# A hybrid decoder layer on 8 cores: constant rows spread by TensorE, split closing norms, regrouped score matmuls and reordered loads

### What does this kernel compute?

```python
def _post(x, f, gate, g, b):
    return _layer_norm(ALPHA * x + gate * f, g, b)

# shift, scale, gate (twice) from silu(c) @ w_ada + b_ada
h = _modulate(x, shift1, scale1)                  # LN without parameters, * (1 + scale) + shift
q, k, v, u, gv = _project(h, w_in, pos, sgu_g, sgu_b)    # rotary on q, k; gelu on u; gelu and LN on gv
a = sliding_window_attention(q, k, v, sinks)      # window 128, 8 heads, 2 kv heads, one sink per head
s = u * (tril(W_s) @ gv + b_s)                    # per chunk of 128 rows
x = _post(x, concat(a, s) @ w_o, gate1, ln1_g, ln1_b)
h = _modulate(x, shift2, scale2)
x = _post(x, (silu(h @ w_gate) * (h @ w_up)) @ w_down, gate2, ln2_g, ln2_b)
```

### What does the change do?

The broadcasts of four constant rows (`sgu_gb`, two rows of `lnv`, `gate1`) to 128 partitions no longer go by DMA: four rows land in four partitions, `spread` multiplies them by a selector on TensorE, and ScalarE copies the result out (`copy_vector`). Input tile 3 is loaded after the second piece of `w_in` has landed. `w_o` is loaded ahead of chunks 4 and 5 of `w_ada`, the samples' gating weights later; chunks 4 and 5 (`gate1`) are worked on in iteration 3, into four different banks. In `scores` the key matmuls of both kv heads come first and the mask matmuls behind them, and the next tile's `transpose_x` stands ahead of `scores`. `close_mixer` goes by halves of 512 columns as the output projection's halves finish. `w_down` comes in two pieces, the first of 14 tiles, and one piece of `w_up` is loaded earlier. At a turn of groups two loads of the next inputs come ahead of the store and the residual load, and the closing norm of the last tile is cut into parts with a `gated` between them. The very last tile's `down`, norm and store go by halves.

```diff
-ADA_IN = {2: (4, 5), 3: (6,), 4: (7,), 5: (8,), 6: (9,), 12: (10,), 13: (11,)}
+ADA_IN = {4: (6,), 5: (7,), 6: (8,), 10: (9,), 12: (10,), 13: (11,)}
+GATE_IN = 3
...
-        WD = [(0, 5), (5, 14), (14, NF)]
+        WD = [(0, 14), (14, NF)]
...
+        trl = WA.take(256, BF16).rearrange("p (g t) -> p g t", g=2)
+        vrow = WA.take(D)[0:4, :]
+        vsel = WA.take(512)[0:4, :].rearrange("p (v n) -> p v n", v=4)
...
+        def gate_banks(c):
+            return {4: (5, 4), 5: (2, 3)}.get(c, (7, 5))
...
+            e.dma_start(out=vrow[0:3, :], in_=vecs[0:3, :]).then_inc(d_row, 16)
+            e.dma_start(out=vrow[3:4, :], in_=b_gate[0:1, :]).then_inc(d_row, 16)
...
             e.wait_ge(d_win[0], 16)
             load_x(2)
-            e.dma_start(out=sgu_gb, in_=vecs[0:1, :].broadcast_to([128, D])).then_inc(d_sgu, 16)
+            e.wait_ge(d_win[1], 16)
             load_x(3)
-            e.dma_start(out=gate1[:], in_=b_gate[0:1, :].broadcast_to([128, D])).then_inc(d_bg1, 16)
-            for i in range(2):
-                e.dma_start(out=lnv[:, i, :], in_=vecs[1 + i:2 + i, :].broadcast_to([128, D])).then_inc(d_ln, 16)
...
+                nxt = GROUPS[g + 1] if g + 1 < NG else []
+                for q in nxt[0:2]:
+                    if q != 3:
+                        load_xa(q)
                 if g:
                     store_y(qs[0] - 1)
                     load_res(qs[1])
-                nxt = GROUPS[g + 1] if g + 1 < NG else []
-                for q in nxt:
-                    if q != 3:
-                        load_xa(q)
+                for q in nxt[2:]:
+                    load_xa(q)
                 for q in qs[:-1]:
                     store_y(q)
                     if q + 2 < NQ:
                         load_res(q + 2)
-            store_y(NQ - 1)
+            for half in range(2):
+                c = slice(half * 512, (half + 1) * 512)
+                e.wait_ge(s_y, NQ + half)
+                e.dma_start(out=y_dst(NQ - 1)[:, c], in_=res[(NQ - 1) % 2][:, c]).then_inc(d_y[(NQ - 1) % 2], 16)
...
             e.dma_start(out=wsT_sb, in_=wsT[0]).then_inc(d_wsT, 16)
-            e.dma_start(out=wsTs_sb, in_=wsT[1]).then_inc(d_wsT, 16)
             e.dma_start(out=trl, in_=trilT.rearrange("g p t -> p g t")).then_inc(d_trl, 16)
             e.dma_start(out=ind, in_=hind).then_inc(d_ind, 16)
+            e.dma_start(out=w_o_sb, in_=w_o.rearrange("(k p) n -> p k n", p=128)).then_inc(d_wo, 16)
             terms_x(1)
             load_ada(4)
             load_ada(5)
-            e.dma_start(out=w_o_sb, in_=w_o.rearrange("(k p) n -> p k n", p=128)).then_inc(d_wo, 16)
             terms_x(2)
             load_ada(6)
+            e.dma_start(out=wsTs_sb, in_=wsT[1]).then_inc(d_wsTs, 16)
...
-                if p == 3:
+                if p == 4:
                     load_ada(7)
                     load_ada(8)
-                if p in (4, 5, 6):
-                    load_ada(p + 5)
+                if p in (5, 6, 7):
+                    load_ada(p + 4)
...
+                if p == NPOS + 1:
+                    e.wait_ge(s_txr, NQ)
+                    load_piece(wub, w_up, 1, d_wub)
                 if mixed(a):
                     terms_close(a)
                     x1_gain(a)
             e.wait_ge(d_x1[0], x1_stored(15)[1])
             e.wait_ge(d_x1[1], x1_stored(16)[1])
-            load_piece(wub, w_up, 1, d_wub)
             load_piece(wgb, w_gate, 2, d_wgb)
             load_piece(wub, w_up, 2, d_wub)
-            e.wait_ge(s_wo, NQ)
-            for n in (1, 2):
-                load_down(*WD[n], d_wd[n])
+            e.wait_ge(s_wo, 2 * NQ)
+            load_down(*WD[1], d_wd[1])
...
-                for grp, b in ((1, 7), (0, 5)):
-                    if grp == 1:
-                        e.wait_ge(s_ada, ADA_NO[c - 1] - c % 2)
-                    else:
-                        e.wait_ge(s_ada, ADA_NO[c - 1])
-                        e.wait_ge(s_gl, p)
+                e.wait_ge(s_sTe, 1)
+                for n, grp in enumerate((1, 0)):
+                    if c // 2 == 5:
+                        e.wait_ge(s_ada, ADA_NO[c - 1] - (c % 2 if n == 0 else 0))
+                        if n:
+                            e.wait_ge(s_gl, p)
                     for k in range(8):
-                        ins = e.matmul(out=bank(b), lhsT=siluTe[:, grp, k, :], rhs=wa[:, k, :], start=(k == 0), stop=(k == 7))
+                        ins = e.matmul(out=bank(gate_banks(c)[n]), lhsT=siluTe[:, grp, k, :], rhs=wa[:, k, :],
+                                       start=(k == 0), stop=(k == 7))
                     ins.then_inc(s_adamm, 1)
...
+            def mask(b, mk):
                 return e.matmul(out=b, lhsT=ident[:], rhs=mask_sb[:, mk, :].unsqueeze(1).broadcast_to([128, 4, 128]),
                                 start=False, stop=True)
...
-                        queries = qkT[r, t % 2, 0:512]
-                        masked_scores(bank(1 + 2 * kvh), qkT[r, (t - 1) % 2, 512:640], queries, 0 if t == 1 else 1)
-                        ins = masked_scores(bank(2 + 2 * kvh), qkT[r, t % 2, 512:640], queries, 2)
-                    ins.then_inc(s_sc, 1)
+                    for n in range(2):
+                        e.matmul(out=bank(1 + 2 * kvh + n), lhsT=qkT[r, (t - 1 + n) % 2, 512:640], rhs=qkT[r, t % 2, 0:512],
+                                 start=True, stop=False)
+                for kvh in range(2):
+                    mask(bank(1 + 2 * kvh), 0 if t == 1 else 1)
+                    mask(bank(2 + 2 * kvh), 2).then_inc(s_sc, 1)
...
                     for k in range(8):
                         ins = e.matmul(out=bank(6 + half), lhsT=mixcatT[:, k, :], rhs=w_o_sb[:, k, half * 512:(half + 1) * 512],
                                        start=(k == 0), stop=(k == 7))
-                ins.then_inc(s_wo, 1)
...
+                    ins.then_inc(s_wo, 1)
...
+                if q == NQ - 1:
+                    for half in range(2):
+                        for f in range(NF):
+                            ins = e.matmul(out=bank(b + half), lhsT=hidT[:, f, t * 128:(t + 1) * 128],
+                                           rhs=wd_sb[:, f, half * 512:(half + 1) * 512], start=(f == 0), stop=(f == NF - 1))
+                        ins.then_inc(s_dn, 1)
+                    return
...
+            def spread(v):
+                if v == 0:
+                    e.wait_ge(s_vsel, 1)
+                    e.wait_ge(d_row, 32)
+                    e.wait_ge(s_ada, ADA_NO[3])
+                else:
+                    e.wait_ge(s_vec, v)
+                for half in range(2):
+                    ins = e.matmul(out=bank(2 + half), lhsT=vsel[:, v, :], rhs=vrow[:, half * 512:(half + 1) * 512],
+                                   start=True, stop=True)
+                ins.then_inc(s_vm, 1)
...
+            spread(0)
+            spread(1)
...
+                if p == 1:
+                    spread(2)
+                    spread(3)
+                    e.wait_ge(s_vec, 4)
                 if p - 1 in PREP:
                     transpose_h2(PREP[p - 1])
+                if p == GATE_IN:
+                    e.wait_ge(s_ex, 2 * (p - 1))
+                    ada_gate(4, p)
+                    ada_gate(5, p)
+                    e.wait_ge(s_ada, ADA_NO[5])
...
                 if late:
                     transpose_mix(p - 1)
+                if p + 1 < NPOS:
+                    transpose_x(p + 1)
                 if early:
                     scores(p)
-                if p + 1 < NPOS:
-                    transpose_x(p + 1)
...
+            def copy_vector(v):
+                e.wait_ge(s_vm, v + 1)
+                e.copy(out=(sgu_gb, lnv[:, 0, :], lnv[:, 1, :], gate1[:])[v], in_=bank(2, 2)).then_inc(s_vec, 1)
...
-                m = p
-                f_ = bank(6, 2)
-                xt = x1s[m % 2]
-                e.wait_ge(s_wo, m)
-                if p == 1:
-                    e.wait_ge(s_ada, ADA_NO[5])
-                own.done(e.tensor_tensor(out=f_, in0=f_, in1=(gate_s if p == SMP else gate1)[:], op=ALU.mult))
-                own.settle()
-                if m > 2:
-                    e.wait_ge(d_x1[m % 2], 16 * ((m - 1) // 2))
-                e.scalar_tensor_tensor(out=xt, in0=xb(p), scalar=ALPHA, in1=f_, op0=ALU.mult, op1=ALU.add).then_inc(s_txr, 1)
-                e.wait_ge(s_txr, m)
-                if m > 1:
-                    e.wait_ge(s_rs, m - 1)
-                stats_a(xt, st, mv, s_mv)
+                xt = x1s[p % 2]
+                for half in range(2):
+                    c = slice(half * 512, (half + 1) * 512)
+                    f_ = bank(6 + half)
+                    e.wait_ge(s_wo, 2 * p - 1 + half)
+                    if p == 1:
+                        e.wait_ge(s_ada, ADA_NO[5])
+                    own.done(e.tensor_tensor(out=f_, in0=f_, in1=(gate_s if p == SMP else gate1)[:, c], op=ALU.mult))
+                    own.settle()
```

(140 more changed lines are left out.)

9 lines of the change are left out of this document (4 added, 5 removed).

### What does the profiler show before the change?

One profiled execution on the slowest core, in us unless ns is written; L12 is line 12 of the kernel. 1 busy time (PEld: TensorE's weight loads), 2 busy tenths in 40 slices (PEclk: granted clock), 3 DMA queues, 4 the chain that ended last, 5 costly groups with the idle time before them and its releaser, 6 DMA issues.

```text
span 937.4 us, 15236 instructions; the slowest of 8 cores (926.7 to 937.4 us)
## 1 busy us (share of the span) xinstructions
PE 798.6 (85%) x5145; PEld 437.9 (47%) x5145; DVE 421.0 (45%) x861; ACT 337.2 (36%) x588; POOL 242.1 (26%) x349
## 2 busy tenths in 40 slices
PE   0228889988899978799698999899989998999895
PEld 0113344544444434456344654465446544654772
DVE  4214365656665655334145335433453254316415
ACT  2125467787777777424101420142013201310110
POOL 2322257566576655441000000000000000000000
PEclk9998899999999989799989999999999999999998
DMA  9999997931249981449913001300130013001101
GB/s 155 154 209 183 150 169 142 167 103 49 84 106 182 209 154 53 101 125 191 165 47 135 23 1 45 135 24 2 45 134 24 1 45 134 2 1 68 69 1 45
DMA packets 49549, 89.90 MB, mean 96 GB/s; under 512 B 10033, under 2 KB 30225, under 8 KB 49442
## 3 DMA queue, kind: packets, MB, share of 16 engines
q0 software_dynamic: 34144, 37.49, 29.1%
q1 hardware_dynamic: 15330, 51.45, 16.7%
HBM read 108.07 MB, written 20.32 MB: 137 GB/s over the span
## 4 chain that ended last, share of the span: by engine, by line
PE 54%; DMA 16%; DVE 12%; issue 6%; POOL 4%; ACT 3%; SPq 2%; another core or an unknown queue 1%; DVEq 0%; POOLq 0%; ACTq 0%
PE ps L907 17%; PE ps L888 11%; PE ps L892 11%; DMA W<-w_in 5%; DMA W<-w_down 5%; PE ps L849 4%; PE ps L704 3%; DVE st L1191 2%; DMA RX<-xp 2%; PE ps L678 2%; DVE ps L1358 1%; DVE RX L1362 1%; PE ps L753 1%; PE ps L754 1%
## 5 line engine op out<-in xcount | busy, mean ns | idle before, releaser
L1176 ACT ACTIVATE sg<-ps 128x384 f32<-128x384 f32 (+1 forms) x132 | 61.6, 470 | 346.4 <-PE ps L888 346.3
L907 PE MATMUL ps<-W,RH 128*128 128x512 bf16 x748 | 164.4, 382 | 11.1 <-DMA W<-w_down 11.1
L1375 DVE TENSOR_TENSOR RH<-sg,ps 128x384 bf16<-128x384 f32 (+1 forms) x132 | 69.5, 531 | 176.8 <-PE ps L892 141.4
L704 PE MATMUL ps<-W,RH 128*128 128x512 bf16 (+1 forms) x552 | 122.1, 373 | 20.7 <-DMA W<-w_in 12.8
L907 PEld LDWEIGHTS ps<-W,RH 128*128 128x128 bf16 x748 | 73.4, 98 | 100.4 <-issue 14.3
L888 PE MATMUL ps<-RH,WA 128*128 128x384 bf16 (+1 forms) x528 | 95.7, 326 | 18.5 <-DVE RH L1375 18.5
L892 PE MATMUL ps<-RH,WA 128*128 128x384 bf16 (+1 forms) x528 | 96.0, 327 | 0.0
L888 PE MATMUL ps<-RH,RX 128*128 128x384 bf16 (+1 forms) x528 | 91.9, 317 | 0.0
L892 PE MATMUL ps<-RH,RX 128*128 128x384 bf16 (+1 forms) x528 | 91.9, 317 | 0.0
L704 PEld LDWEIGHTS ps<-W,RH 128*128 128x128 bf16 x552 | 53.7, 102 | 74.3 <-issue 33.7
L520 POOL TENSOR_SCALAR rsP<-mvP 128x1 f32<-128x1 f32 x17 | 3.8, 221 | 320.3 <-DVE mvP L1193 320.3
(11 more groups left out here) (155 smaller groups left out, 970.0 us busy)
## 6 DMA issues: line engine op xcount, KB each, us to landing
RX<-w_ada POOLq DMA_DIRECT2D x12, 1024.0 KB, 27.8
RR<-x1d SPq DMA_DIRECT2D x24, 512.0 KB, 3.6
x1d<-RX SPq DMA_DIRECT2D x17, 512.0 KB, 4.2
yp<-RR SPq DMA_DIRECT2D x16, 512.0 KB, 2.7
RX<-xp SPq DMA_DIRECT2D x12, 512.0 KB, 8.2
xa<-x1d SPq DMA_DIRECT2D x10, 512.0 KB, 5.4
WA<-w_gate POOLq DMA_DIRECT2D x1, 2816.0 KB, 26.5
WA<-w_up POOLq DMA_DIRECT2D x1, 2816.0 KB, 33.9
```

The lines of the kernel that those rows point to most:

```text
L704: ins = e.matmul(out=out[:, 0:w], lhsT=hT[:, k, :], rhs=w_in_sb[:, k, c0:c0 + w], start=(k == 0), stop=(k == 7))
L907: ins = e.matmul(out=bank(b + half), lhsT=hidT[:, f, t * 128:(t + 1) * 128], rhs=wd_sb[:, f, half * 512:(half + 1) * 512], start=(f == 0), ...
L1176: e.activation(out=sg[:, (f % 2) * 384:(f % 2) * 384 + N], in_=bank(2 * (f % 2))[:, 0:N], func=AF.Silu).then_inc(s_si, 1)
L1375: e.tensor_tensor(out=hidT[:, f, 0:N], in0=sg[:, (f % 2) * 384:(f % 2) * 384 + N], in1=bank(2 * (f % 2) + 1)[:, 0:N], op=ALU.mult).then_in ...
```

### How fast was the old version?

| | before |
|---|---|
| time, median of 3 (lowest, highest) | 934.84 us (933.72, 935.72) |
| the profiled execution's own time, and its span | 938.91 us, 937.4 us |
| spans of the 8 cores | 926.7 to 937.4 us |
| granted TensorE clock, by core | 0.961 to 0.977 |
| TensorE matmul busy | 798.6 us (85%) |
| VectorE, ScalarE, GpSimd busy | 421.0, 337.2, 242.1 us |
| TensorE busy and idle in 0 to 60 us | 8.16, 51.84 us |
| TensorE busy in 180 to 280 us (mixer, steady) | 89.49 of 100 us |
| TensorE busy in 420 to 500 us (first `down`) | 68.84 of 80 us |
| TensorE busy in 860 to 937.4 us | 62.72 of 77.4 us |
| mean busy share of the DMA engines, first 140 us | 1.0 and over |

### What was expected?

TensorE, busy 85% of the span, was taken to set the pace from 70 us on, the DMA engines before that. Gains of 10 + 11 + 10 + 5 + 1 + 3 = 40 us took 935 to 895 us, range 880 to 912.

### What happened to the run time?

The edit saved 4.9% of the run time.

The changed kernel takes 889.58 us, median of 4 runs (888.7 to 891.5), beside 935.28 us (933.72 to 937.71) for the kernel before on the same chip: a ratio of 0.951, 95% interval 0.949 to 0.954, or 45.7 us less. The profiles are of the slowest core, 937.4 us long before (core 1) and 889.1 us after (core 4).

A forecast was written before the change was run, and what follows sets the result against it.

The forecast's parts named there:

- the turns: Turns between groups: loads ahead of the store and the split norm save 10 us of TensorE's 18.5 us wait for gated.
- the scores: Mixer iterations: six of eight score matmuls could gain 0.09 us each, 0.5 us in each of 17 iterations, 5 us counted.
- the start: Kernel start: 10 us from w_in, 5 us from input tiles, against 5 us for spreading the rows; net 10 us.
- w_down: First down: the 11.1 us wait for w_down goes, as 14 tiles are asked for before the mixer ends; 11 us.
- the tail: Kernel end, where VectorE and GpSimd work alone: halves, the first done beforehand, and centring during GpSimd's part, 3 us less.
- strongest counter-case: gate1's chunks and spreads stall first iterations by 25 us, w_down's earlier transfers delay loads 20 us: about 940 us; slower 0.03.
- w_in's second piece: Start: it needs 22.2 us while broadcasts and input tiles share the DMA engines, about 12 without them; 10 us less.
- The spreads and copies: Start: eight 512-column f32 matmuls on TensorE and four ScalarE copies in a chain, 5 us of it on the path.
- Late input tiles: Up to about 140 us, where input tiles arrive late: relief of the DMA engines gives 5 us more.
- Halves of `close_mixer` and the transposes ahead of the scores: Mixer: the order of transposes and the halves of close_mixer give at most another 1 us.

### Why the prediction held, and which of its terms did not

Predicted were 895 us in a range of 880 to 912; measured 889.6 us, so 45.7 us less than before where 40 were forecast. That the total came so close is in part luck: the turns and the scores were put too low, the start and `w_down` too high, and the misses partly cancel. By like points of the two traces, which lie 48.3 us apart, the start gave 3.0 us (forecast 10), the mixer behind it 10.2 (5 for the scores and 1 for the rest), the earlier `w_down` 13.1 less the 6.6 lost ahead of the first `down` (11), the turns between groups 26.1 (10) and the tail 2.4 (3).

**Main cause.** The largest part of the gain is at the turns between groups of the feed-forward stage, where TensorE waited for gated products (the products of gate and up that VectorE hands it) and then ran slowly. From the first group's `down` to the last's it took 453.8 us before and 414.6 us after, 39.2 us less, with TensorE never idle in it after. Of that, 13.1 us are the first `down` itself, which stood 11.1 us for `w_down` before and took 41.8 us instead of 28.7. The rest, 26.1 us, is the turns. With the turn's old order of loads and the old order of the closing norm both put back the kernel took 913.5 us, and the stretch 438.0 us instead of 414.6, so 23.4 of the 26.1 us are shown for these two. The remaining 2.7 us are between two cores' traces and were not isolated.

**The turns were forecast at 10 us: mechanism right, size wrong by more than half.** The forecast took the 18.5 us for which TensorE waited on the gated products and gave back 10. Nearly all of these waits went. Idle time was only part of the price: before, after waits of 3.05 and 3.26 us the next block of eight matmuls took 2.56 and 2.72 us instead of 1.46, as the granted clock went to the lower of its two levels (0.50 from 608 to 612.5 us, behind the second of these waits). A wait of 5.73 us in the kernel with the old loads cost 8.2 us of its group. The Trainium skill's page "TensorE: Matmul & The Clock Gate", section "What's actually happening", gives 1.2 GHz for the held-back clock and 2.4 GHz for the full one. The trace agrees with the ratio of two: granted clock 0.50 in that stretch, 1.00 in the stretch without gaps.

**Which of the two edits carried the turns** the forecast left open. The order of loads decides: with it alone put back the kernel took 921.3 us, 31.7 more, of which up to 5 us may be the difference between sets of runs; the stretch of the turns took 448.2 us instead of 414.6. SyncE works through its list in order, and the load of the next input stood behind a store that waits for VectorE's last pass of the norm and behind a residual load that waits for that store. When that input came, VectorE had stood 7.87 us in its statistics, with the gated products that TensorE needs behind them. The split norm, put back alone, cost 10.8 us (8.5 in the trace of the stretch). But with the old loads the split norm is a loss: 921.3 us with it, 913.5 without, because the norm cut into parts ends later, and the store and the load behind it go out later with it: by 1.5 us at the first turn. Besides, that load took 5.8 us instead of 4.3, which is not explained.

**w_down: forecast 11 us; the wait went, but about half of the gain was paid back.** The wait of 11.1 us did go, and with the slow matmuls behind it 13.1 us. The forecast named, as part of its strongest counter-case, that the earlier transfer might hold up others, and left it out of the sum; this is the step that it had wrong. The input of tile 3, issued at 396.5 us, was there at 411.6; VectorE stood 7.1 us, TensorE 5.07 us, and its next two blocks took 5.2 instead of 2.9 us. From the mixer's last output projection to the first `down` the changed kernel needs 67.2 us, the one before 60.6. The first piece of `w_down` had landed by 397.1 us; beside the input ran the 1 MB of `w_up` that the same edit had moved ahead, from 385.8 us, while `w_down` was under way, to 410.1 us. With the old loads of `w_down` and `w_up` the wait of 5.07 us went and the wait for `w_down` came back: 7.8 us gained ahead of the first `down`, 10.1 lost behind it. That kernel was 7.4 us slower in all, 3.5 by the ratio to the kernel before, which is not clear of the noise. Which of the two loads is to blame was not tried apart.

**Scores: forecast 5 us, worth about 9.** The forecast counted 0.09 us for each of six changes between 64-row and 128-row matmuls, 0.5 us in each of 17 iterations; there are 16 with such scores. Eight matmuls took 2.47 us alternating and 1.42 us grouped. The mask matmuls went from 0.32 to 0.22 us each, as reckoned; the four key matmuls took 0.55 us together, 0.14 us each, which was not. With the masks put back behind each key matmul the kernel took 900.0 us, 10.4 more (9 by the ratio), and the last output projection of the mixer began 8.8 us later, about half of the 16.8 us of TensorE's time saved.

**Start: forecast 10 us, through the earlier arrival of w_in's second piece and of input tiles. The step was wrong and the net smaller.** That piece did arrive earlier, 39.9 us after its issue instead of 47.5 before, but it bought nothing: with the broadcasts back the first output projection began at 94.6 us instead of 95.6. The spreads and copies, about 13 us of TensorE time with waits for the copies of 1.25, 3.85 and 1.35 us between them, took its place; the forecast put 5 us of them on the path. What the DMA engines gain shows behind it, in `w_ada`'s second gate chunk, which was no longer 3.8 us late: with the broadcasts back the second output projection began at 129.2 us instead of 123.3, and the kernel took 896.8 us, 7.2 more (4 by the ratio, 6 in the trace at tile 17). The 11.4 us by which the first output projection begins earlier than in the kernel before are mostly two other things. The two gate chunks, 8.2 us there, were put off by one iteration, and 8.4 us are paid back in the next one. And `w_o`, loaded ahead of them now, is no longer waited for, a term that the forecast did not have; the wait before:

```profile
PE ps L849 <- DMA W<-w_o: 4.4, 1, 4.4
```

Late input tiles, put at 5 us up to about 140 us, were not what the broadcasts cost: VectorE waited 2.59 us for one at 130 us before, and for none there with the broadcasts back.

**Tail: forecast 3 us, measured 2.4** from the last group's `down` to the end. VectorE's timeline after, the first operation on the last half and the last pass:

```profile
880.83 0.68 DVE L1493 TENSOR_TENSOR ps<-ps,gate 128x512 f32<-128x512 f32 x1
...
885.14 1.42 DVE L1509 SCALAR_TENSOR_TENSOR RR<-RR,rsP,lnv 128x512 f32<-128x512 f32 x2 [0.17 <-DVE RR L1503]
```

From the start of the work on the last half to the last pass's end it is 5.7 us; before, 8.1 us for the whole row.

**Halves of `close_mixer` and the transposes ahead of the scores** were forecast at 1 us and were not isolated. What is left for them is not known closely. The four experiments on the norm and loads at the turns together, `w_down`, the scores and the broadcasts sum to 48.9 us by their times (23.9 + 7.4 + 10.4 + 7.2), more than the 45.7 measured, but to 36 us by their ratios to the kernel before on the same chip.

### What carries over to other kernels?

In an engine's DMA list, a transfer that waits for a late result holds back all behind it: put the loads that the next stage needs ahead of the stores that wait, and look for it wherever splitting or delaying a computation moves such a store (31.7 us here). Price a wait of TensorE with the slow matmuls behind it, not by its idle time alone. When loads are moved earlier, list what else is in flight then; a late input of 0.5 MB took back 7.8 us here where the earlier weights gained 10.1.

### What did the hardware show that was not expected?

Four matmuls of 64 rows and 512 columns, two on the lower and two on the upper half of the rows, took 0.55 us from the start of the first to the start of the matmul behind them, 0.14 us each, while four of 128 rows took 0.87 us. The changed kernel's timeline has them start in two pairs, the two of a pair together:

```profile
199.00 0.39 PE L800 MATMUL ps<-RH 64*128 64x512 bf16 x2
...
199.23 0.38 PE L800 MATMUL ps<-RH 64*128 64x512 bf16 x2
```

So matmuls of 64 rows overlap two by two when nothing of 128 rows stands between; on which half each of a pair works, the records do not say. The Trainium skill, page "TensorE: Matmul & The Clock Gate", section "The mechanism", says that weight loads for other row groups are pulled ahead of running matmuls, so that such tiles overlap; by that section the trace agrees, with 0.55 us for the four. Alternating with 128-row matmuls each took 0.32 us, 0.10 us more than the 0.22 us of like matmuls in a row.

A wait of 0.99 us at the third step of a group cost 1.2 us of the group, one of 5.73 us cost 8.2 us: the short gap left the eight matmuls behind it at 1.46 us, the long one at 2.72 us. Between these, in the kernel with loads and norm both put back, waits of 1.51, 2.02, 2.44 and 2.88 us were followed by eight matmuls in 1.46, 1.99, 2.35 and 2.71 us.
